# Dilated attention of one layer, done by head pairs and key residues on one core

## The edit

The three groups of a head are no longer treated alike. For the dilations 4 and 16, queries, keys and values are ordered by token number modulo 4, and each of the four sets of 64 queries meets only the 64 keys of the same residue. For dilation 1, the queries are in the same new order and meet all 256 keys, in both tiles. A unit is now one pair of heads and one tile of 128 queries, 8 units in all: head 2p sits on rows 0 to 63 of the array for the logits and on columns 0 to 63 for the values, head 2p+1 on the other halves. The values of the groups 1 and 2 are projected together by residue (`v12`, the one into PSUM partitions 0 to 63, the other into 64 to 127), with 64 columns of weights for each matmul. The bias table is laid out anew, read with stride 4 for group 0, by 12 transfers instead of 3. Two projection tiles stand in each unit, and the last `values` comes after two tiles of the up-projection.

```diff
-    j = np.arange(384) - 127
+    j = np.concatenate([np.arange(512) - 255, 4 * (np.arange(128) - 63)])
...
-        bias = region(27648, NH, NG, T)
+        bias = region(27648, TT, NH, 384)
...
-        vR = region(F0 + 18938, TT, 1536)
-        PT = region(F0 + 22010, 2, 3, P)
-        LG = region(S0, 2, NG * T)
+        vR = region(F0 + 18938, TT, AW)
+        v12 = region(F0 + 19962, 4, AW)
+        PT = region(F0 + 22010, 2, 384)
+        LG = region(S0, 2, 2, 384)
...
-        tiles += [(f"v{i}", u, None, vR[:, u, 512 * i:512 * i + 512], 1.0) for i in range(3) for u in range(TT)]
+        tiles += [("v0", u, None, vR[:, u, :], 1.0) for u in range(TT)]
+        tiles += [("v12", r, None, v12[:, r, :], 1.0) for r in range(4)]
...
-        units = [(h, tile) for h in range(NH) for tile in (1, 0)]
-        NU = len(units)
+        NU = NH
...
-            for g in range(NG):
-
-                src = bass.AP(bias_rows.tensor, g * NH * 384, [[1, P], [384, NH], [1, T]])
-                pool.dma_start(bias[:, :, g, :], src).then_inc(S["bias_in"], 16)
+            for r in range(4):
+                src = bass.AP(bias_rows.tensor, r, [[4, 64], [640, NH], [1, T]])
+                o = 64 * (r % 2)
+                pool.dma_start(bias[o:o + 64, r // 2, :, 0:T], src).then_inc(S["bias_in"], 16)
+                for g in (1, 2):
+                    src = bass.AP(bias_rows.tensor, g * NH * 640 + 512, [[1, 64], [640, NH], [1, 64]])
+                    c0 = T + 64 * (g - 1)
+                    pool.dma_start(bias[o:o + 64, r // 2, :, c0:c0 + 64], src).then_inc(S["bias_in"], 16)
...
+                    if blk in ("q0", "q1", "q2", "k1", "k2"):
+                        src, dst = src.rearrange("p (j r) -> p r j", r=4), dst.rearrange("p (r j) -> p r j", r=4)
...
             def exponents(n):
-                h, tile = units[n]
-                w = NG * P * (tile + 1)
+
+                i = n % 2
                 act.wait_ge(S["neg_max"], n + 1)
-                act.activation(LG[:, n % 2, 0:w], LG[:, n % 2, 0:w], ACT.Exp, bias=small[:, 8 + n % 2:9 + n % 2],
-                               accum_out=small[:, 10 + n % 2:11 + n % 2]).then_inc(S["expd"], 1)
+                for e in range(2):
+                    act.activation(LG[:, i, e, :], LG[:, i, e, :], ACT.Exp, bias=small[:, 232 + 2 * i + e:233 + 2 * i + e],
+                                   accum_out=small[:, 236 + 2 * i + e:237 + 2 * i + e]).then_inc(S["expd"], 1)
 
             exponents(0)
             evac(G_TILE)
+            evac(G_TILE + 1)
             for n in range(NU - 1):
                 exponents(n + 1)
-                evac(G_TILE + 1 + n)
+                evac(G_TILE + 2 + 2 * n)
+                evac(G_TILE + 3 + 2 * n)
...
-                    weights_in(pe, blk)
+                    if blk == "v12":
+                        weights_in(pe, "v1")
+                        weights_in(pe, "v2")
+                    else:
+                        weights_in(pe, blk)
...
+                    elif blk == "v12":
+                        keys = hR[:, k, :].rearrange("p (s b) -> p b s", b=4)[:, 3 - c, :]
+                        mm(psum[0:64, bank_of(j), :], keys, block_of("v1")[:, k, :], start=(k == 0), stop=(k == KC - 1))
+                        last = mm(psum[64:128, bank_of(j), :], keys, block_of("v2")[:, k, :], start=(k == 0), stop=(k == KC - 1))
...
             def logits(n):
-                h, tile = units[n]
-                b = 2 * (n % 2)
-                w = P * (tile + 1)
+
+                p, tile, b = n // 2, n % 2, 2 * (n % 2)
                 if n >= 2:
                     pe.wait_ge(S["neg_max"], n - 1)
-                r = 64 * (h % 2)
-                for g in range(NG):
-                    t = 4 * g + h // 2
-                    last = mm(psum[:, b + g * w // 512, (g * w) % 512:(g * w) % 512 + w],
-                              qT[r:r + 64, t, tile * P:tile * P + P], kT[r:r + 64, t, T - w:T] if tile == 0 else kT[r:r + 64, t, :],
-                              start=True, stop=True)
+                for e in range(2):
+                    r = 64 * e
+                    mm(psum[:, b + e, 0:T], qT[r:r + 64, p, tile * P:tile * P + P], kT[r:r + 64, p, :], start=True, stop=True)
+                for g in (1, 2):
+                    for o in range(2):
+                        for e in range(2):
+                            r, q = 64 * e, 2 * tile + o
+                            c0 = T + 64 * (g - 1)
+                            last = mm(psum[64 * o:64 * o + 64, b + e, c0:c0 + 64], qT[r:r + 64, 4 * g + p, 64 * q:64 * q + 64],
+                                      kT[r:r + 64, 4 * g + p, 64 * (3 - q):64 * (3 - q) + 64], start=True, stop=True)
                 last.then_inc(S["logit_ready"], 1)
 
             def turned(n):
 
-                h, tile = units[n]
                 pe.wait_ge(S["prob_ready"], n + 1)
-                for half in range(tile + 1):
-                    i = (n // 2) * 3 + (n % 2) * 2 + half
-                    if i >= 2:
-                        pe.wait_ge(S["pt_done"], i - 1)
-                    for g in range(NG):
-                        o = (g * (tile + 1) + half) * P
-                        last = nc.tensor.transpose(psum[:, 4 + i % 2, g * P:g * P + P], LG[:, n % 2, o:o + P], ident)
-                    last.then_inc(S["pt_ready"], 1)
+                if n:
+                    pe.wait_ge(S["pt_done"], n)
+                for e in range(2):
+                    for i in range(3):
+                        last = nc.tensor.transpose(psum[:, 4 + e, i * P:i * P + P], LG[:, n % 2, e, i * P:i * P + P], ident)
+                last.then_inc(S["pt_ready"], 1)
 
             def values(n):
 
-                h, tile = units[n]
-                r, o = 64 * (h % 2), tile * P
-                if tile == 1 and h >= 2:
-                    pe.wait_ge(S["o_done"], h - 1)
-                for half in range(tile + 1):
-                    i = (n // 2) * 3 + (n % 2) * 2 + half
-                    pe.wait_ge(S["pt_done"], i + 1)
-                    for g in range(NG):
-                        u = half if tile else 1
-                        last = mm(psum[r:r + 64, 6, o:o + P], vR[:, u, g * AW + h * HD:g * AW + h * HD + HD],
-                                  PT[:, i % 2, g, :], start=(g == 0 and half == 0), stop=(g == NG - 1 and half == tile))
-                if tile == 0:
+                p, tile = n // 2, n % 2
+                pe.wait_ge(S["pt_done"], n + 1)
+                if tile == 0 and p:
+                    pe.wait_ge(S["o_done"], p)
+                for half in range(2):
+                    for e in range(2):
+                        h = 2 * p + e
+                        mm(psum[64 * e:64 * e + 64, 6, tile * P:tile * P + P], vR[:, half, h * HD:h * HD + HD], PT[:, e, half * P:half * P + P],
+                           start=(half == 0), stop=False)
+                for o in range(2):
+                    for e in range(2):
+                        h = 2 * p + e
+                        c0 = tile * P + 64 * o
+                        last = mm(psum[64 * e:64 * e + 64, 6, c0:c0 + 64], v12[:, 2 * tile + o, h * HD:h * HD + HD], PT[:, e, T + 64 * o:T + 64 * o + 64],
+                                  start=False, stop=(o == 1))
+                if tile:
                     last.then_inc(S["o_ready"], 1)
 
             logits(0)
             logits(1)
             project(G_TILE)
+            project(G_TILE + 1)
             pe.wait_ge(S["or_done"], 2)
             pe.wait_ge(S["proj_evac"], G_TILE)
-            for n in range(NU):
+            for n in range(NU - 1):
                 turned(n)
                 if n + 2 < NU:
                     logits(n + 2)
-                if n + 1 < NU:
-                    project(G_TILE + 1 + n)
+                project(G_TILE + 2 + 2 * n)
                 values(n)
-
-            weights_in(pe, "upr")
-            for j in range(8):
+                project(G_TILE + 3 + 2 * n)
+            turned(NU - 1)
+
+            def up_rwkv(j):
+
                 if j >= 4:
                     pe.wait_ge(S["g_done"], j - 3)
                 for f in range(FT):
                     last = mm(psum[:, j % 4, 0:T], wb_up[(number["upr"] + 1) % NB][:, f, j * P:j * P + P], orT[:, f, :], start=(f == 0), stop=(f == FT - 1))
                 last.then_inc(S["up_mm"], 1)
+
+            weights_in(pe, "upr")
+            up_rwkv(0)
+            up_rwkv(1)
+            values(NU - 1)
+            for j in range(2, 8):
+                up_rwkv(j)
             weights_in(pe, "upa")
-            pe.wait_ge(S["o_done"], NH)
+            pe.wait_ge(S["o_done"], NH // 2)
...
             def biased(n):
 
-                h, tile = units[n]
-                w = P * (tile + 1)
-                b = 2 * (n % 2)
-                i = n % 2
+                p, tile, i = n // 2, n % 2, n % 2
                 dve.wait_ge(S["logit_ready"], n + 1)
                 if n >= 2:
```

(64 more changed lines are left out.)

## The computation

```python
DILATED_GROUPS = ((128, 1), (512, 4), (2048, 16))

for g, (window, dilation) in enumerate(DILATED_GROUPS):
    table_g = rel_bias[:, g * ATTN_HEADS_PER_GROUP:(g + 1) * ATTN_HEADS_PER_GROUP]
    num, den, mx = dilated_group_attention(
        qkv[:, :, 0, g], qkv[:, :, 1, g], qkv[:, :, 2, g], table_g, window, dilation)
    nums.append(num); dens.append(den); maxes.append(mx)
m_all = jnp.max(jnp.stack(maxes), axis=0)
wts = [jnp.exp(mx - m_all) for mx in maxes]
num_tot = sum(w[..., None] * n for w, n in zip(wts, nums))
den_tot = sum(w * d for w, d in zip(wts, dens))
o_attn = (num_tot / den_tot[..., None]).reshape(B, S, ATTN_WIDTH).astype(x.dtype)
z_attn = proj[..., OFF_ATTN_GATE:OFF_RWKV]
y_attn = (o_attn * jax.nn.silu(z_attn)) @ w_up_attn[l]
```

## Baseline

| what | value |
|---|---|
| time, median of 3 | 1940.1 us |
| profiled execution, its own time | 1938.71 us |
| its span in the profile | 1936.9 us |
| TensorE matmul (PE) busy | 1410.5 us, 73% of the span |
| VectorE (DVE) busy | 483.5 us, 25% |
| ScalarE (ACT) busy | 155.2 us, 8% |
| chain of waits: DMA / PE / DVE | 54% / 40% / 4% of the span |
| attention stage, first logits to last values | 282.9 to 389.1 us |
| PE busy from 310 to 370 us | 60.00 of 60 us, granted clock 1.00 |
| DVE busy from 310 to 370 us | 27.62 us |
| DMA share from 310 to 370 us | 0.28 to 0.29 |
| timeline, one head: two units and two projection tiles, start to start | 317.72 to 330.96 us |
| the same, the two projection tiles in it | 3.74 and 3.73 us |

### Profiler output for the unedited kernel

One profiled execution on the slowest core, in us unless ns is written; L12 is line 12 of the kernel. 1 busy time (PEld: TensorE's weight loads), 2 busy tenths in 40 slices (PEclk: granted clock), 3 DMA queues, 4 the chain that ended last, 5 costly groups with the idle time before them and its releaser, 6 DMA issues.

```text
span 1936.9 us, 21868 instructions
## 1 busy us (share of the span) xinstructions
PE 1410.5 (73%) x10170; PEld 768.7 (40%) x10170; DVE 483.5 (25%) x699; ACT 155.2 (8%) x311; POOL 12.6 (1%) x25
## 2 busy tenths in 40 slices
PE   7999999999998796556565565555755557555565
PEld 6888577863854342122121221212312122121221
DVE  3443234436235422011110111101111011110112
ACT  3200021102102300000000000000000000000001
POOL 0000000000000000000000000000000000000000
PEclk9999999999999887778778777777787777777778
DMA  6324261242316599999999999999999999999996
GB/s 241 131 89 153 89 234 65 87 141 75 127 49 280 240 385 431 430 431 431 431 431 434 432 436 430 431 431 431 431 431 431 431 432 434 431 433 431 429 432 263
DMA packets 49342, 629.86 MB, mean 325 GB/s; under 512 B 2746, under 2 KB 3869, under 8 KB 36388
## 3 DMA queue, kind: packets, MB, share of 16 engines
q1 hardware_dynamic: 46464, 619.19, 76.1%
q0 software_dynamic: 2224, 8.17, 1.3%
q10 hardware_dynamic: 564, 1.10, 0.2%
HBM read 627.37 MB, written 1.09 MB: 324 GB/s over the span
## 4 chain that ended last, share of the span: by engine, by line
DMA 54%; PE 40%; DVE 4%; ACT 1%; issue 1%; DVEq 0%
DMA arena<-in_w_down 19%; DMA arena<-in_w_gate 18%; DMA arena<-in_w_up 17%; PE psum L771 11%; PE psum L1266 7%; PE psum L1308 3%; PE psum L1100 3%; PE psum L773 2%; PE psum L1024 1%; PE psum L842 1%; PE psum L1163 1%; PE psum L982 1%; PE psum L953 1%; PE psum L1134 1%; PE psum L1005 1%; PE psum L1127 1%
## 5 line engine op out<-in xcount | busy, mean ns | idle before, releaser
L1266 PE MATMUL psum<-arena 128*32 128x352 f32 x4096 | 412.4, 568 | 278.7 <-DMA arena<-in_w_gate 139.8
L1308 PE MATMUL psum<-arena 128*32 128x512 f32 x1408 | 234.9, 783 | 182.7 <-DMA arena<-in_w_down 179.7
L1266 PEld LDWEIGHTS psum<-arena 128*32 128x32 f32 x4096 | 151.4, 133 | 532.4 <-issue 222.3
L771 PE MATMUL psum<-arena 128*128 128x256 f32 x976 | 221.1, 382 | 0.0
L1308 PEld LDWEIGHTS psum<-arena 128*32 128x32 f32 x1408 | 65.4, 135 | 348.0 <-issue 246.7
L771 PEld LDWEIGHTS psum<-arena 128*128 128x128 f32 x976 | 181.9, 189 | 30.0 <-issue 3.1
L1800 DVE TENSOR_TENSOR arena<-psum,arena 128x1024 f32<-128x1024 f32 x30 | 36.7, 1224 | 407.8 <-PE psum L1318 407.8
L1783 DVE COPY arena<-psum 128x256 f32<-128x256 f32 x16 | 6.8, 425 | 305.2 <-PE psum L1294 305.2
L1792 DVE TENSOR_TENSOR arena<-psum,arena 128x704 f32<-128x704 f32 x16 | 14.3, 892 | 259.9 <-PE psum L1266 259.9
L721 ACT ACTIVATE arena<-psum 128x1024 f32<-128x1024 f32 x15 | 15.4, 1024 | 778.4 <-PE psum L1308 778.4
L1788 DVE RECIPROCAL arena<-arena 128x704 f32<-128x704 f32 x16 | 72.9, 4554 | 0.5
(11 more groups left out here) (355 smaller groups left out, 1023.6 us busy)
## 6 DMA issues: line engine op xcount, KB each, us to landing
arena<-in_w_gate SPq DMA_DIRECT2D x32, 5632.0 KB, 46.5
arena<-in_w_up SPq DMA_DIRECT2D x31, 5632.0 KB, 45.8
arena<-in_w_down SPq DMA_DIRECT2D x30, 5632.0 KB, 48.1
arena<-in_w_in SPq DMA_DIRECT2D x24, 2048.0 KB, 8.3
arena<-in_w_out SPq DMA_DIRECT2D x4, 2048.0 KB, 7.8
arena<-in_w_down SPq DMA_DIRECT2D x2, 2816.0 KB, 27.1
arena<-in_w_up SPq DMA_DIRECT2D x1, 4224.0 KB, 12.3
arena<-bias_rows POOLq DMA_DIRECT2D x3, 1024.0 KB, 6.2
```

The source lines that it names most:

```text
L771: last = mm(o, block_of(blk)[:, k, c * P:c * P + P], rhs[:, k, :], start=(k == 0), stop=(k == KC - 1))
L1266: last = mm(psum[32 * j:32 * j + CAP, b + n, 0:HALFQ], XC[e % 2][:, k, :], region(o, HALFQ), start=(k == 0), stop=(k == KC - 1))
L1308: last = mm(psum[32 * g:32 * g + CAP, 4 + n, :], HT[:, i, :], region(spot(pos), 512), start=(i < 4), stop=(i >= FPP - 4))
```

## Forecast, written ahead of the run

The prediction took TensorE to bound the kernel where the change acts. Attention saves 27 us less about 5 for gaps, so 22; the value projection adds 2: -22 + 2 = -20 us, giving 1920 us, between 1908 and 1933.

## Timing with the edit

The edit saved 1.4% of the run time.

| what | before | after |
|---|---|---|
| time, median of 4 | 1938.68 us | 1911.33 us |
| lowest and highest | 1936.62 to 1940.91 us | 1910.40 to 1912.62 us |
| span of the profiled execution | 1936.9 us | 1908.6 us |
| ratio of after to before | | 0.9863, 95% interval 0.9851 to 0.9875 |

The kernel became 27 us faster (1938.68 - 1911.33 = 27.35). The fourth execution of the kernel before moved its median from 1940.1 to 1938.68 us. The groups by form of the attention's stretch of the kernel after, from 275 to 380 us, PE matmuls only, answer to the earlier trace rows. L971 and L977 are the logits (256 and 64 columns), L988 the transposes, L1000 and L1006 the values (128 and 64 columns).

A forecast was written before the change was run, and what follows sets the result against it.

The forecast's parts named there:

- TensorE bounds the stage, and the saving reaches the end undiminished: Attention stretch, 310 to 370 us: TensorE always busy; its saving starts the DMA-bound expert stream that much earlier.
- The attention's busy time falls from 50.4 to about 23 us: Attention logits, transposes and values on TensorE: counted records give 4.2 + 4.0 + 7.5 + 4.3 + 2.9 = 23 us, 27 us less.
- the factor of 2: Attention logits and values: the old cost of a record was halved where two halves of the array run side by side.
- 5.77 us for one head: Attention before the change: one head costs 13.24 us with 7.47 us of projections, leaving 5.77, or 46 us for eight heads.
- Gaps at each switch of work eat about 5 us: Attention on TensorE: gaps at switches of work and group starts take about 5 of the 27 us, leaving 22.
- start of each group: Attention on TensorE: part of the gaps term, which with switches of work was to eat about 5 us.
- The value projection costs 2 us more: Value projection, groups 1 and 2: records double from 64 to 128, but column halves run together, costing about 2 us more.
- The strongest way to a slower kernel: Value projection: column halves run serially, adding 28.9 us while attention saves only 13; about 1956 us; chance of slower 0.05.
- Bias transfers and strided copies have slack: Bias table transfers and strided copies: they have slack; no time was charged for them in the sum.

## Afterwards

### Why the prediction was right

**The main cause.** The gain of 27.35 us (1938.68 to 1911.33 us) arises on TensorE, between the first logits of the attention and the output projection behind it: 134.9 us before, 107.6 us after. Its larger part comes from matmuls of two heads that now run side by side on different halves of the array. TensorE waited there for under 1 us before and after, and its attention matmuls went from 50.4 to 24.3 us of busy time. Three parts make the gain up, read from this stretch in the traces; in the two kernels between, TensorE does the dilations 4 and 16 over all keys, as before the change:

| kernel | stretch | step |
|---|---|---|
| before | 134.9 us | |
| new units of two heads, all keys, heads in turn | 125.9 us | -9.0 |
| the same, heads side by side in the queue | 116.3 us | -9.6 |
| only the keys of the same residue (the change) | 107.6 us | -8.7 |

The middle step is shown by order alone, since the two kernels have the same matmuls. So is the cost of undoing it in the changed kernel: with its own matmuls put head after head, it took 1923.98 us instead of 1911.33, of which an estimated 2.4 us are 16 more changes of form. The first step is largely the same cause, because neighbouring heads still overlapped where they met: an estimate from the starts of the records is 7 us. The other parts of that step, fewer stretches of attention work (a gain) and all keys for dilation 1 in both tiles (a cost), were not separated; by the same estimate they are about 4 us each. So the side-by-side order is the largest part, and the keys left out are worth a third. The tiling page of the Trainium skill, "TensorEngine Tiling (Array Packing)", section Theoretical Speedup, gives up to 2 times for operands of at most 64 columns or rows. The trace agrees where the stretches are long: 128 records of 512 columns on alternating column halves took 28.6 us, and 64 of full width 28.9 us by the old rate.

**"TensorE bounds the stage, and the saving reaches the end undiminished."** Right. The output projection began 27.4 us earlier, the second block's output projection 27.2 us, the experts 28.3 us, and the span ended 28.3 us earlier (the last 1.1 us of that arise in the second block, which the change does not touch). The expert stream, which DMA bounds, started that much sooner and kept its length.

**"The attention's busy time falls from 50.4 to about 23 us."** Right within 1.4 us: 24.3 us. The logits took 5.6 + 3.7 us (forecast 4.2 + 4.0), the transposes 6.5 (7.5), the values 5.3 + 3.2 (4.3 + 2.9). Side by side was worth a factor of 1.5 to 1.6 on these short stretches (260 to 175 ns, 134 to 83 ns), not the factor of 2 that the prediction took. The overlap itself was full: four 256-column records of two heads took 0.63 us from start to next form, exactly as long as two of one head. What was not halved is the start and end of each stretch. The transposes made up for some of it. The prediction also read 5.77 us for one head from the timeline, by taking off the durations of two projection tiles; from start to start they take 2 x 3.67 us, which leaves 5.90 us. Its sum did not use this number.

**"Gaps at each switch of work eat about 5 us."** This term was wrong as a separate charge, and its 5 us are the larger part of the 9 us (1920 forecast, 1911 measured) by which the forecast was too slow. Of the rest, 1.7 us are the value projection below, and 1.4 us the kernel before, which the forecast took at 1940.1 us. A change from one kind of matmul to another does cost something: with one more change in each of seven units the stretch grew by 1.0 us, 0.15 us for each. But the kernel before paid for such changes too. It had six stretches of attention work for each head, 48 in all; the new one has 8 units with values, transposes and logits, in at most five forms, 40 in all. The number of changes did not rise, and the busy times already hold the start and end of each stretch, so nothing more was to be taken off: the busy time fell by 26.1 us and the stretch by 27.3 us. The "start of each group" that the term also names shows in the 2.4 us by which logits and values together exceeded their forecast.

**"The value projection costs 2 us more."** It cost 0.3 us: from the recurrence step ahead of it to the first logits it was 95.9 us before and 96.2 us after, with twice the records. The strongest way to a slower kernel, full-height matmuls on two column halves that run one after the other, did not come about. How near it lay is shown by the run in which the halves came in blocks of eight or sixteen records instead of in turn: 1926.70 us, 15 us of the 27 gone. That is half of what full serial running would cost, as the blocks still overlapped where they met. The overlap depends on the order in which the program issues the matmuls.

**"Bias transfers and strided copies have slack."** Right: the logits began at 282.8 us (282.9 before), and the only new wait of TensorE in the stage was 0.6 us, for ScalarE's first copy out of the one PSUM bank that two projection tiles in a row now share. Two waits of the kernel before, 0.9 us together, are gone.

### What to carry to other kernels

Matmuls that fill only half of the array's rows or columns are paid at full price unless one of the next few in the queue lies on another half; so count, beside the columns, which part of the array each neighbour uses, and alternate heads or halves in the innermost loop. Doubling the number of half-width matmuls can be free in this way, and the same instructions in blocks lose it. When busy times before and after are compared, take no extra charge for gaps unless the number of changes of work rises.

### What the runs showed of the hardware that was not expected

Matmuls did not start strictly in program order. With all matmuls of one head placed ahead of those of the other, the other head's first values record started after five of the first head's last eight, and its first logits record after one of the first head's last four. In the value projection in blocks, the second column half's first record started at 223.56 us and the first half's last three at 223.98, 224.41 and 224.84 us. In both cases a record on a free part of the array started while three records ahead of it in the program waited for theirs. The page "TensorE: Matmul & The Clock Gate" of the Trainium skill, section "Part 3: Packing small matmuls — row/col tiling", says that matmuls start and end in program order; these traces differ from it where two parts of the array are in use, and the measurement decides.

A change of work costs 0.15 us where it could be isolated (a projection tile cut in two around the logits). In a short stretch such a fixed cost weighs much: two 256-column logits records of one head took 0.63 us to the next form, while within a longer stretch such records start 0.215 us apart.
